# Summing the squares of the inputs on TensorE, step by step, instead of on GpSimd

## The chip, the cores and the metric

The kernel runs on the 8 cores of one Trainium2 chip, the same program on each, with no traffic between them. The metric is the device time of the slowest core, in microseconds (us).

## The reference

One layer of a streaming encoder over 1024 prompt frames and 32 sample frames. Every frame is normalised and multiplied by one wide matrix; what follows (a gated delta rule, latent attention, an output projection, a last norm) takes its inputs from that product.

```python
def rmsnorm(x, w):
    xf = x.astype(jnp.float32)
    y = xf * lax.rsqrt(jnp.mean(xf * xf, axis=-1, keepdims=True) + EPS)
    return (y * w.astype(jnp.float32)).astype(x.dtype)

# mixer_layer, D_MODEL = 2048
hproj = rmsnorm(x, ln_in_w) @ w_in
...
y = x + jnp.concatenate([o_g, o_m], axis=-1) @ w_out
```

The change touches only `mean(xf * xf)` of the first norm: for each frame the sum of 2048 squares.

## The kernel before

Each core holds 1024 frames as columns (two halves of 512, `cut(c)`), and the 2048 model dimensions as 16 steps `k` of 128 partitions. `project` computes the wide product in 49 column tiles of the weights, in the order `ORDER`. A "whole" tile takes all 1024 frames, with inputs and weights each split into a rounded high and a low part: for every `k` and half three products are accumulated (`terms`), so six matmuls of 512 columns. An "own" tile takes the core's own 133 or 136 frames only, in plain float32 (line 539).

The norm's factor is applied after the product. So the product starts at once on inputs times `ln_w`, and the sum of squares must be there only when the first tile is moved out of PSUM.

The beginning, called the front here, is the first three tiles (`FRONT`), all whole, numbered 0 to 2; tile 0 is 80 columns wide, the others 128. They run in four quarters `q` of four steps `k`. In quarters 0 to 2 the three tiles take turns at every `k` (18 matmuls a step); in the last quarter tile 0 does its four steps, then tile 1, then tile 2. Meanwhile, step by step:

- SyncE's queue loads the inputs of step k into one of three buffers (`load_x`), when the square and the low part of step k-3 are done.
- ScalarE (`split_x`) writes the high part (line 319), a copy of the own frames (line 320) and the square into one of two buffers `act_out[:, k % 2]` (line 322). Before the square it waits until GpSimd has added the square of step k-2. At set steps it also rounds a quarter of a tile's weights (`high`, line 328), of which four fit; a further one waits for TensorE to finish with the one four before (`split_used`).
- VectorE writes the low part of the inputs (line 379) and of the weights (`low`, line 385). TensorE waits for both.
- GpSimd adds the squares into `rstd_b` (lines 303 and 306), 128 partitions by 1024 frames.

After tile 0 of the last quarter `sum_squares` (lines 501 to 505) multiplies the finished `rstd_b` by a matrix of ones, which adds up the 128 partitions: two float32 matmuls of 512 columns into two PSUM banks, `side[0]` and `side[1]`. VectorE takes mean plus EPS of each half (line 438), ScalarE the root (line 336), VectorE the reciprocal and one correction step (lines 444 to 447). Then VectorE moves tiles 0 to 2 out of PSUM (lines 407 and 410).

TensorE meanwhile goes on with tiles 1 and 2, then with two own tiles, 3 and 4, that use `side` again (`ASIDE`), and then with tile 5, which needs tile 2's banks: it waits until tile 2 is moved out.

The `Ledger` gives each engine counters of what it has done; `X.wait(eng, k, "name")` makes `eng` wait until engine X has done `name` of step k.

Of the kernel before, what the change touches and what calls it, by code (L numbers as in the profile page):

```python
# [27 lines left out]
KT = D_MODEL // P  # L28
# [117 lines left out]
def project(nc, a, d, par, ident, out, stored, g_all, g_hi, g_lo, beta, eg, egl, edl, eg_in, egl_in):  # L146
# [10 lines left out]
    RAW, SPLIT, XS, HK, QUARTERS = 6, 4, 3, KT // 2, 4  # L157
# [4 lines left out]
    with ExitStack() as ctx:  # L162
        s = Space(nc, ctx, "proj")
# [7 lines left out]
        act_out = s.sb("act_out", [P, 2, T])  # L171
        rstd_b = s.sb("rstd_b", [P, T])
        cstate = s.sb("cstate", [P, QKV_TILES, PRE])
        tails = s.sb("tails", [P, QKV_TILES, PRE])
        acc = [[s.ps(f"acc{u}{c}", [P, HALF_T]) for c in range(2)] for u in range(ACC)]
        side = [s.ps(f"side{i}", [P, HALF_T]) for i in range(2)]
# [8 lines left out]
        ones, upper, strict, late = (region[:, at + P * k:at + P * k + P] for k in range(4))  # L185
# [9 lines left out]
        def acc_before(t):  # L195

            return t - 2 * ACC if FRONT <= t - ACC < FRONT + ASIDE else t - ACC

        PE = Ledger(s, "pe", p0=["p0"], p1=["p1"], q0=["h0"], q1=["h1"], q2=["h2"], side=["ssq0", "ssq1", "tok", "cum"])
        ACTS = Ledger(s, "act", x=["h", "own", "sq"], hi=["hi"], silu=["silu"], decays=["root", "alog", "beta", "e", "ln", "g_hi", "eg"])  # L200
        DVE = Ledger(s, "dve", x=["l"], lo=["lo"], e0=["e0"], e1=["e1"], conv=["state", "c0", "c1", "c2", "c3"], zero=["zero"],
                     decays=["var0", "var1", "r", "rr", "vrr", "half", "rstd", "v", "neg", "min", "max", "beta1", "beta2", "beta", "sum", "times", "g0", "g_in", "g", "g_lo", "eg_in"])
        POOL = Ledger(s, "pool", start=["ones"], sum=["sum"], tails=["tails"])
        par_in, bakr_in, bakr_back, tails_out = (s.sem(n) for n in ("par_in", "bakr_in", "bakr_back", "tails_out"))
        x_in = [s.sem(f"x_in{u}") for u in range(XS)]
        w_in = [s.sem(f"w_in{u}") for u in range(RAW)]
# [1 line left out]
        cut = lambda c: slice(HALF_T * c, HALF_T * c + HALF_T)  # L208
# [19 lines left out]
        def split_used(eng, n):  # L228

            if n >= 0:  # L230
                f, q = SPLITS[n]
                PE.wait(eng, f, ("h0", "h1", "h2", "p1")[q])

# [17 lines left out]
        def _(sp):  # L251
# [7 lines left out]
            def load_w(t, u):  # L259
# [4 lines left out]
                else:  # L264
                    PE.wait(sp, before, "p0")
                src = a["w_bakr"] if t == 0 else a["w_tiles"][t - 1]
# [29 lines left out]
        @block.gpsimd  # L296
        def _(pool):
            POOL.done(pool.memset(ones, 1.0), 0, "ones")

            for k in range(KT):  # L300
                ACTS.wait(pool, k, "sq")
                if k == 0:
                    POOL.done(pool.tensor_copy(rstd_b[:], act_out[:, 0]), 0, "sum")
                else:
                    POOL.wait(pool, k - 1, "sum")
                    POOL.done(pool.tensor_tensor(rstd_b[:], rstd_b[:], act_out[:, k % 2], ALU.add), k, "sum")  # L306
            for n, t in enumerate(conv):
                b = n % 2
                DVE.wait(pool, n, "state")
                first = T if t in nth_whole else OWN  # L310
                POOL.done(pool.tensor_copy(tails[:, tail_row(tiles[t])], pre[:, b, first:first + PRE]), n, "tails")  # L311

        @block.scalar
        def _(act):

            def split_x(k):
                act.wait_ge(x_in[k % XS], 16 * (k // XS + 1))
                ln_w = par[:, R_LN + k:R_LN + k + 1]
                ACTS.done(act.activation(hn_hi[:, k], xs[:, k % XS], ACT.Copy, scale=ln_w), k, "h")  # L319
                ACTS.done(act.activation(hn_own[:, k], xs[:, k % XS, T - OWN_Q:], ACT.Copy, scale=ln_w), k, "own")  # L320
                POOL.wait(act, k - 2, "sum")
                ACTS.done(act.activation(act_out[:, k % 2], xs[:, k % XS], ACT.Square), k, "sq")  # L322

            def high(f, q):
                t, n, i = whole[f], size(whole[f]), order(f, q)
                loaded(act, t, q // 2)
                split_used(act, i - SPLIT)
                ACTS.done(act.copy(w_hi[:, i % SPLIT, :, 0:n], raw_quarter(t, q)[:, :, 0:n]), i, "hi")  # L328

            act.wait_ge(par_in, 16)  # L330
            for k in range(KT):
                split_x(k)
                for n in SPLIT_AT.get(k, ()):
                    high(*SPLITS[n])
            DVE.wait(act, 0, "var1")
            ACTS.done(act.activation(rstd_b[:], act_out[:, 1], ACT.Sqrt), 0, "root")
            tok_v = side[1][:, 0:2 * W].rearrange("p (c x) -> p c x", x=BA)
            for t in range(N):
                b, n = t % 2, kept(t)
                f = nth_whole.get(t)  # L340
                if f is not None and FRONT - 1 <= f and f + 1 < len(whole):
                    for q in range(QUARTERS):
                        high(f + 1, q)
                if t in nth_conv:
                    DVE.wait(act, nth_conv[t], "c3")
                else:
                    moved(act, t)
                if t in nth_silu:
                    ACTS.done(act.activation(act_out[:, b, 0:n], act_out[:, b, 0:n], ACT.Silu), nth_silu[t], "silu")  # L349
                    ACTS.wait(act, nth_silu[t], "silu")  # L350
                name, j = tiles[t]
                dst = d["bakr"] if name == "bakr" else d[name][j]
                act.dma_start(dst, act_out[0:size(t), b, 0:n]).then_inc(stored[b], 16)
                if t == whole[4]:
                    act.wait_ge(bakr_in, 16 * 8)
                    ACTS.done(act.activation(alog, alog, ACT.Exp), 0, "alog")
                    PE.wait(act, 0, "tok")
                    ACTS.done(act.activation(beta[:], tok_v[:, :, 0:HEADS], ACT.Exp, scale=-1.0), 0, "beta")
                    DVE.wait(act, 0, "min")
                    ACTS.done(act.activation(e, neg, ACT.Exp), 0, "e")  # L360
                    ACTS.wait(act, 0, "e")
                    ACTS.done(act.activation(ln, e, ACT.Ln, bias=1.0), 0, "ln")
                if t == whole[6]:
                    DVE.wait(act, 0, "g")
                    ACTS.done(act.copy(g_hi[:], g_all[:]), 0, "g_hi")
                    PE.wait(act, 0, "cum")
                    for k, e_out in enumerate((eg, egl, edl)):
                        act.activation(e_out[:], side[1][:, W * k:W * k + W].rearrange("p (c h) -> p c h", h=HEADS), ACT.Exp)
                    for k, e_out in enumerate((eg_in, egl_in)):
                        last = act.activation(e_out[:], side[1][:, 3 * W + HEADS * k:3 * W + HEADS * k + HEADS], ACT.Exp)  # L370
                    ACTS.done(last, 0, "eg")

        @block.vector
        def _(dve):
# [13 lines left out]
            def move(t):  # L388
# [12 lines left out]
                else:  # L401
                    if t >= 2:
                        dve.wait_ge(stored[b], 16 * (t // 2))
                    to, scale = act_out[0:n, b, 0:frames(t)], rstd_b[0:n, T - frames(t):]
                PE.wait(dve, t, "p0")
                w0 = HALF_T if f is not None else frames(t)
# [27 lines left out]
                for n in SPLIT_AT.get(k, ()):  # L434
                    low(*SPLITS[n])
            for c in range(2):
                PE.wait(dve, 0, f"ssq{c}")
                DVE.done(dve.tensor_scalar(act_out[:, 1, cut(c)], side[c][:], 1.0 / D_MODEL, EPS, ALU.mult, ALU.add), 0, f"var{c}")
            ACTS.wait(dve, KT - 1, "sq")
            own(KT - 1, "l")  # L440
# [12 lines left out]
            for t in range(N):  # L453
                f = nth_whole.get(t)
# [35 lines left out]
        def _(pe):  # L490
# [7 lines left out]
                elif k % QK == QK - 1 and c == 1:  # L498
                    PE.done(last, f, f"h{k // QK}")

            def sum_squares():
                POOL.wait(pe, KT - 1, "sum")
                POOL.wait(pe, 0, "ones")
                for c in range(2):
                    PE.done(pe.matmul(side[c][:], ones, rstd_b[:, cut(c)], start=True, stop=True), 0, f"ssq{c}")

            for q in range(QUARTERS):

                for ks in ([[k] for k in range(QK * q, QK * q + QK)] if q < QUARTERS - 1 else [range(QK * q, QK * q + QK)]):
                    for t in range(FRONT):  # L510
                        for k in ks:
                            DVE.wait(pe, k, "l")
                            if k % QK == 0:
                                DVE.wait(pe, order(t, q), "lo")
                            for c in range(2):
                                terms(t, t, c, k)
                        if t == 0 and q == QUARTERS - 1:
                            sum_squares()
            for t in range(FRONT, N):
                f = nth_whole.get(t)  # L520
                if t < FRONT + ASIDE:
# [11 lines left out]
                else:  # L533
                    n = frames(t)
                    ACTS.wait(pe, KT - 1, "own")
                    for k in range(KT):
                        if k % HK == 0:
                            loaded(pe, t, k // HK)
                        last = pe.matmul(acc_of(t)[:, 0:n], w_raw[:, raw(t, k // HK), k % HK], hn_own[:, k, OWN_Q - n:], start=(k == 0), stop=(k == KT - 1))  # L539
                    PE.done(last, t, "p0")  # L540
                if t == whole[3]:
# [3 lines left out]
                    for j in range(TOKEN_TILES):  # L545
                        last = pe.transpose(side[1][:, BA * j:BA * j + BA], ba[:, P * j:P * j + P], ident[0:BA, 0:BA])
# [13 lines left out]
def tail_row(tile):  # L560

    name, j = tile
    return {"q": 0, "k": HEADS, "v": 2 * HEADS}[name] + j
# [1434 lines left out]
```

## Time and profile before

| | us |
|---|---|
| median of 2 runs | 1138.63 (1135.67 and 1141.6) |
| the profiled execution | 1137.33 |
| its span, from the first to the last instruction of the slowest core, core 3 | 1135.5 |
| the spans of the eight cores | 1118.6 to 1135.5 |
| TensorE busy in that span | 1029.6 (91%) |
| GpSimd busy | 185.4 (16%) |
| VectorE busy | 492.2 (43%) |
| ScalarE busy | 315.8 (28%) |

Busy time counts an instruction from its start to its end. Matmuls overlap: one begins before the row of the one before has ended, so what a matmul costs a dense stream is the distance between two starts, not the length of a row. A float32 matmul of this kernel shows as two rows, two weight loads and two matmuls. The profile abbreviates: PE is TensorE, PEld its weight loads, DVE is VectorE, ACT ScalarE, POOL GpSimd, SP SyncE.

### The profile page before, as it was taken

What the parts mean: (1) busy time and instruction counts of PE and PEld (TensorE: products, weight loads), DVE (VectorE), ACT (ScalarE), POOL (GpSimd) and SP (SyncE); (2) the same over time, 40 slices, a digit from 0 to 9 for tenths busy, and PEclk for the clock granted to TensorE, in tenths of its full rate; (3) what the DMA queues carried; (4) which work ended last, traced back from release to release, by engine and by line L of the source; (5) the groups of instructions that cost most, each with busy time, mean ns of one, the idle gap of its engine ahead of it and who ended that gap; (6) DMA issues with size and microseconds to landing.
All of it is one profiled execution on the core that took longest, in us unless ns stands there. A gap on an engine that the chain in (4) does not pass through costs nothing. (4 is left out here: it accounts for less than half of the span.)

```text
span 1135.5 us, 15698 instructions; the slowest of 8 cores (1118.6 to 1135.5 us)
## 1 busy us (share of the span) xinstructions
PE 1029.6 (91%) x6284; PEld 898.8 (79%) x6284; DVE 492.2 (43%) x996; ACT 315.8 (28%) x777; POOL 185.4 (16%) x117
## 2 busy tenths in 40 slices
PE   5989999999999999999986598999997669999895
PEld 4757888888888888888885588888897658886895
DVE  5875123343443333233222466667765852221112
ACT  5730122211111111011003355566642432221001
POOL 4630000000000000000005444444403430000000
PEclk9989999999999999999987898999999779999998
DMA  7338333343334444433356734633100840000781
GB/s 216 124 86 261 96 95 96 96 135 96 96 104 133 123 120 131 109 121 95 96 142 196 170 78 105 152 79 85 47 24 20 205 167 12 1 1 1 238 307 52
DMA packets 75367, 128.02 MB, mean 113 GB/s; under 512 B 17792, under 2 KB 50624, under 8 KB 72992
## 3 DMA queue, kind: packets, MB, share of 16 engines
q1 hardware_dynamic: 63680, 114.04, 36.0%
q10 hardware_dynamic: 11616, 12.99, 3.2%
q8 instruction: 50, 0.82, 0.3%
q14 instruction: 21, 0.17, 0.1%
HBM read 110.71 MB, written 15.20 MB: 111 GB/s over the span
## 5 line engine op out<-in xcount | busy, mean ns | idle before, releaser
L495 PE MATMUL proj_acc<-proj_hn_hi,proj_w_hi 128*128 128x512 f32 (+1 forms) x672 | 266.6, 397 | 20.2 <-DVE proj_w_lo L385 13.6
L495 PE MATMUL proj_acc<-proj_hn_lo,proj_w_hi 128*128 128x512 f32 (+1 forms) x672 | 264.0, 393 | 0.0
L495 PE MATMUL proj_acc<-proj_hn_hi,proj_w_lo 128*128 128x512 f32 (+1 forms) x672 | 264.0, 393 | 0.0
L385 DVE TENSOR_TENSOR proj_w_lo<-proj_w_raw,proj_w_hi 128x512 fp32r<-128x512 f32 (+1 forms) x84 | 70.7, 850 | 243.6 <-ACT proj_w_hi L328 243.6
L495 PEld LDWEIGHTS proj_acc<-proj_hn_hi,proj_w_hi 128*128 128x128 f32 (+1 forms) x672 | 126.1, 188 | 50.4 <-issue 15.5
L495 PEld LDWEIGHTS proj_acc<-proj_hn_hi,proj_w_lo 128*128 128x128 f32 (+1 forms) x672 | 125.9, 187 | 28.7 <-issue 1.1
L495 PEld LDWEIGHTS proj_acc<-proj_hn_lo,proj_w_hi 128*128 128x128 f32 (+1 forms) x672 | 126.2, 188 | 27.5 <-issue 0.8
L328 ACT CAST proj_w_hi<-proj_w_raw 128x512 fp32r<-128x512 f32 (+1 forms) x84 | 50.5, 611 | 266.5 <-PE proj_acc L495 211.2
L539 PE MATMUL proj_acc<-proj_hn_own,proj_w_raw 128*128 128x133 f32 (+1 forms) x832 | 100.9, 282 | 3.8 <-DMA proj_w_raw<-in_w_tiles 3.8
L539 PEld LDWEIGHTS proj_acc<-proj_hn_own,proj_w_raw 128*128 128x128 f32 x832 | 100.1, 194 | 5.2 <-issue 4.0
L311 POOL COPY proj_tails<-proj_region 128x3 f32<-128x3 f32 x24 | 4.5, 186 | 491.6 <-DVE proj_region L418 491.6
L349 ACT ACTIVATE proj_act_out<-proj_act_out 128x133 f32<-128x133 f32 (+1 forms) x40 | 24.6, 614 | 189.3 <-DVE proj_act_out L425 145.3
L425 DVE SCALAR_TENSOR_TENSOR proj_act_out<-proj_region,all_par,proj_act_out 128x1024 f32<-128x1024 f32 (+1 forms) x72 | 70.3, 976 | 2.6
L1814 PE MATMUL mixo_acc<-all_mix,mixo_ring 128*128 128x133 f32 x448 | 55.1, 282 | 0.0
L1814 PEld LDWEIGHTS mixo_acc<-all_mix,mixo_ring 128*128 128x128 f32 x448 | 53.9, 195 | 0.0
L306 POOL TENSOR_TENSOR proj_rstd_b<-proj_rstd_b,proj_act_out 128x1024 f32<-128x1024 f32 x15 | 39.1, 2608 | 24.0 <-ACT proj_act_out L322 23.4
L952 DVE TENSOR_TENSOR gdn_Y<-gdn_Y,gdn_b 128x512 f32<-128x512 f32 x32 | 22.0, 688 | 45.8 <-PE gdn_b L1162 44.9
L379 DVE SCALAR_TENSOR_TENSOR proj_hn_lo<-proj_region,all_par,proj_hn_hi 128x1024 fp32r<-128x1024 f32 x16 | 37.2, 2346 | 10.6 <-ACT proj_hn_hi L319 10.6
L1626 DVE TENSOR_TENSOR mla_pT_lo<-mla_turned,mla_pT_hi 128x512 fp32r<-128x512 f32 (+1 forms) x18 | 10.9, 645 | 67.4 <-ACT mla_pT_hi L1604 67.4
L797 POOL TENSOR_TENSOR gdn_rs<-gdn_sse,gdn_mhalf 128x16 f32<-128x16 f32 x8 | 23.2, 2903 | 100.7 <-DVE gdn_sse L956 100.6
L775 POOL TENSOR_TENSOR gdn_C<-gdn_lmat,gdn_level 128x1024 f32<-128x1024 f32 x16 | 37.7, 2355 | 5.8 <-DVE gdn_nle L964 4.8
L1657 PE MATMUL mla_scores<-keys_kv_hi,keys_ql_hi 128*128 128x512 f32 (+1 forms) x72 | 30.0, 417 | 9.3 <-PEq L1329 9.3
(290 smaller groups left out, 1526.4 us busy)
## 6 DMA issues: line engine op xcount, KB each, us to landing
proj_w_raw<-in_w_tiles SPq DMA_DIRECT2D x96, 512.0 KB, 8.1
mixo_ring<-in_w_out_tiles SPq DMA_DIRECT2D x14, 1024.0 KB, 7.4
proj_region<-in_xT SPq DMA_DIRECT2D x16, 512.0 KB, 4.5
gdn_Lrep<-scratch_blocks SPq DMA_DIRECT2D x16, 512.0 KB
scratch_k<-proj_act_out ACTq DMA_DIRECT2D x8, 512.0 KB, 7.9
scratch_v<-proj_act_out ACTq DMA_DIRECT2D x8, 512.0 KB, 6.7
gdn_kv<-scratch_k SPq DMA_DIRECT2D x8, 512.0 KB, 7.1
gdn_kv<-scratch_v SPq DMA_DIRECT2D x8, 512.0 KB, 8.6
```

Source lines behind the costliest of these rows:

```text
L306: POOL.done(pool.tensor_tensor(rstd_b[:], rstd_b[:], act_out[:, k % 2], ALU.add), k, "sum")
L328: ACTS.done(act.copy(w_hi[:, i % SPLIT, :, 0:n], raw_quarter(t, q)[:, :, 0:n]), i, "hi")
L349: ACTS.done(act.activation(act_out[:, b, 0:n], act_out[:, b, 0:n], ACT.Silu), nth_silu[t], "silu")
L379: DVE.done(dve.scalar_tensor_tensor(hn_lo[:, k], xs[:, k % XS], par[:, R_LN + k:R_LN + k + 1], hn_hi[:, k].bitcast(F32), ALU.mult, ALU.sub ...
L385: DVE.done(dve.tensor_tensor(w_lo[:, i % SPLIT, :, 0:n], raw_quarter(t, q)[:, :, 0:n], w_hi[:, i % SPLIT, :, 0:n].bitcast(F32), ALU.subtract),
L425: DVE.done(dve.scalar_tensor_tensor(y, x[:, k:k + m], taps[k], y, ALU.mult, ALU.add), i, f"c{k}")
L495: last = pe.matmul(acc_of(t, c)[0:n, :], w[:, i, k % QK, 0:n], h[:, k, cut(c)], start=(k == 0 and j == 0), stop=(k == KT - 1 and j == 2))
L539: last = pe.matmul(acc_of(t)[:, 0:n], w_raw[:, raw(t, k // HK), k % HK], hn_own[:, k, OWN_Q - n:], start=(k == 0), stop=(k == KT - 1))
L775: POOL.done(pool.tensor_tensor(C[:], lmat[:, c % 2], level[:, k:k + 1, :].to_broadcast(full), ALU.mult), c, name)
L797: POOL.done(pool.tensor_tensor(rs[:], sse[:], mhalf[:], ALU.pow), c + 2, "rs")
L1657: pe.matmul(dst, (ql_hi, ql_lo)[ww][:, k, cols], (kv_hi, kv_lo)[xx][:, k, keys], start=(k == 0 and j == 0), stop=False)
L1814: last = pe.matmul(acc[m % 4][:, 0:OWN], weights(m)[:, k], mix[:, k], start=(k == 0), stop=(k == KT - 1))
```

## The change

GpSimd no longer adds the squares. After tile 0's terms of every step `k`, TensorE itself multiplies that step's square by the matrix of ones and accumulates in `side[0]` and `side[1]` over the 16 steps: 32 float32 matmuls of 512 columns in place of 2. ScalarE's square of step k waits for TensorE's sum of step k-2, where it waited for GpSimd's. Line 438 waits, for either half, for the sum of the last step; before, it waited for each half by itself.

```diff
-        PE = Ledger(s, "pe", ..., side=["ssq0", "ssq1", "tok", "cum"])
+        PE = Ledger(s, "pe", ..., side=["tok", "cum"], sum=["sum"])
...
-        POOL = Ledger(s, "pool", start=["ones"], sum=["sum"], tails=["tails"])
+        POOL = Ledger(s, "pool", start=["ones"], tails=["tails"])
...
             POOL.done(pool.memset(ones, 1.0), 0, "ones")
-
-            for k in range(KT):
-                ACTS.wait(pool, k, "sq")
-                if k == 0:
-                    POOL.done(pool.tensor_copy(rstd_b[:], act_out[:, 0]), 0, "sum")
-                else:
-                    POOL.wait(pool, k - 1, "sum")
-                    POOL.done(pool.tensor_tensor(rstd_b[:], rstd_b[:], act_out[:, k % 2], ALU.add), k, "sum")
             for n, t in enumerate(conv):
...
-                POOL.wait(act, k - 2, "sum")
+                PE.wait(act, k - 2, "sum")
                 ACTS.done(act.activation(act_out[:, k % 2], xs[:, k % XS], ACT.Square), k, "sq")
...
             for c in range(2):
-                PE.wait(dve, 0, f"ssq{c}")
+                PE.wait(dve, KT - 1, "sum")
                 DVE.done(dve.tensor_scalar(act_out[:, 1, cut(c)], side[c][:], 1.0 / D_MODEL, EPS, ALU.mult, ALU.add), 0, f"var{c}")
...
-            def sum_squares():
-                POOL.wait(pe, KT - 1, "sum")
+            def sum_squares(k):
+                ACTS.wait(pe, k, "sq")
                 POOL.wait(pe, 0, "ones")
                 for c in range(2):
-                    PE.done(pe.matmul(side[c][:], ones, rstd_b[:, cut(c)], start=True, stop=True), 0, f"ssq{c}")
+                    last = pe.matmul(side[c][:], ones, act_out[:, k % 2, cut(c)], start=(k == 0), stop=(k == KT - 1))
+                PE.done(last, k, "sum")
...
                             for c in range(2):
                                 terms(t, t, c, k)
-                        if t == 0 and q == QUARTERS - 1:
-                            sum_squares()
+                            if t == 0:
+                                sum_squares(k)
```

## Rows read from the trace of the kernel before

**Rows 1.** Stretches, core 3: busy PE, PEld, DVE, ACT, POOL; granted clock; DMA; GB/s

```profile
20.00:40.00 20.00, 19.35 (x85) 14.53 (x84) 17.65 (x8) 13.59 (x19) 14.03 (x6) 1.00 0.48 161
...
60.00:80.00 20.00, 15.70 (x56) 9.79 (x54) 14.04 (x8) 9.30 (x12) 8.04 (x4) 0.83 0.22 65
...
200.00:600.00 400.00, 394.31 (x2092) 340.94 (x2090) 143.91 (x233) 59.00 (x99) 4.48 (x26) 0.99 0.39 114
```

**Rows 2.** TensorE in order of time, the front: start, duration, [idle before, releaser]

```profile
12.29 0.69 PE L495 MATMUL proj_acc<-proj_hn_hi,proj_w_hi 128*80 128x512 f32 x1 [12.29 <-DVE proj_w_lo L385]
...
16.58 0.40 PE L495 MATMUL proj_acc<-proj_hn_lo,proj_w_hi 128*128 128x512 f32 x1
...
22.62 0.40 PE L495 MATMUL proj_acc<-proj_hn_hi,proj_w_hi 128*80 128x512 f32 x1
...
26.77 0.40 PE L495 MATMUL proj_acc<-proj_hn_hi,proj_w_hi 128*80 128x512 f32 x1
...
33.47 0.40 PE L495 MATMUL proj_acc<-proj_hn_hi,proj_w_lo 128*128 128x512 f32 x1
34.52 0.47 PE L495 MATMUL proj_acc<-proj_hn_hi,proj_w_hi 128*128 128x512 f32 x1 [0.65 <-DVE proj_w_lo L385]
...
52.04 0.47 PE L495 MATMUL proj_acc<-proj_hn_hi,proj_w_hi 128*128 128x512 f32 x1 [0.66 <-DVE proj_w_lo L385]
...
68.51 0.40 PE L495 MATMUL proj_acc<-proj_hn_hi,proj_w_lo 128*80 128x512 f32 x1
72.75 0.71 PE L495 MATMUL proj_acc<-proj_hn_hi,proj_w_hi 128*80 128x512 f32 x1 [3.84 <-DVE proj_hn_lo L379]
...
78.36 1.88 PE L505 MATMUL proj_side<-proj_rstd_b,proj_region 128*128 128x512 f32 x4
...
80.31 0.40 PE L495 MATMUL proj_acc<-proj_hn_lo,proj_w_hi 128*128 128x512 f32 x1
```

**Rows 3.** VectorE in order of time, beside and without a GpSimd addition

```profile
11.08 1.06 DVE L385 TENSOR_TENSOR proj_w_lo<-proj_w_raw,proj_w_hi 128x320 fp32r<-128x320 f32 x1 [0.24 <-ACT proj_w_hi L328]
...
29.07 0.69 DVE L385 TENSOR_TENSOR proj_w_lo<-proj_w_raw,proj_w_hi 128x512 fp32r<-128x512 f32 x1 [1.52 <-ACT proj_w_hi L328]
30.13 1.28 DVE L379 SCALAR_TENSOR_TENSOR proj_hn_lo<-proj_region,all_par,proj_hn_hi 128x1024 fp32r<-128x1024 f32 x1 [0.36 <-ACT proj_hn_hi L319]
31.88 2.50 DVE L385 TENSOR_TENSOR proj_w_lo<-proj_w_raw,proj_w_hi 128x512 fp32r<-128x512 f32 x1 [0.47 <-ACT proj_w_hi L328]
...
69.33 6.68 DVE L379 SCALAR_TENSOR_TENSOR proj_hn_lo<-proj_region,all_par,proj_hn_hi 128x1024 fp32r<-128x1024 f32 x2
```

**Rows 4.** GpSimd in order of time

```profile
10.76 1.04 POOL L303 COPY proj_rstd_b<-proj_act_out 128x1024 f32<-128x1024 f32 x1 [9.82 <-ACT proj_act_out L322]
...
31.42 2.41 POOL L306 TENSOR_TENSOR proj_rstd_b<-proj_rstd_b,proj_act_out 128x1024 f32<-128x1024 f32 x1 [4.95 <-ACT proj_act_out L322]
...
69.26 5.66 POOL L306 TENSOR_TENSOR proj_rstd_b<-proj_rstd_b,proj_act_out 128x1024 f32<-128x1024 f32 x2 [0.41 <-ACT proj_act_out L322]
```

**Rows 5.** ScalarE in order of time, one step with a cast

```profile
63.45 0.62 ACT L328 CAST proj_w_hi<-proj_w_raw 128x512 fp32r<-128x512 f32 x1 [6.84 <-PE proj_acc L495]
63.97 1.15 ACT L319 ACTIVATE proj_hn_hi<-proj_region,all_par 128x1024 fp32r<-128x1024 f32 x1
...
65.33 1.04 ACT L322 ACTIVATE proj_act_out<-proj_region 128x1024 f32<-128x1024 f32 x1
```

**Rows 6.** VectorE after the sum

```profile
79.42 0.69 DVE L438 TENSOR_SCALAR proj_act_out<-proj_side 128x512 f32<-128x512 f32 x1 [3.42 <-PE proj_side L505]
80.28 0.69 DVE L438 TENSOR_SCALAR proj_act_out<-proj_side 128x512 f32<-128x512 f32 x1 [0.17 <-PE proj_side L505]
...
93.29 0.69 DVE L407 TENSOR_TENSOR proj_act_out<-proj_acc,proj_rstd_b 80x512 f32<-80x512 f32 x1
93.90 0.68 DVE L410 TENSOR_TENSOR proj_act_out<-proj_acc,proj_rstd_b 80x512 f32<-80x512 f32 x1
```

**Rows 7.** TensorE at the end of the front: tile 5's first matmul

```profile
100.75 0.47 PE L495 MATMUL proj_acc<-proj_hn_hi,proj_w_hi 128*128 128x512 f32 x1 [2.32 <-DVE proj_act_out L407]
```

More of the change, by code:

```diff
@@ L197, in acc_before @@
             return t - 2 * ACC if FRONT <= t - ACC < FRONT + ASIDE else t - ACC
-        PE = Ledger(s, "pe", p0=["p0"], p1=["p1"], q0=["h0"], q1=["h1"], q2=["h2"], side=["ssq0", "ssq1", "tok", "cum"])
+        PE = Ledger(s, "pe", p0=["p0"], p1=["p1"], q0=["h0"], q1=["h1"], q2=["h2"], side=["tok", "cum"], sum=["sum"])
         ACTS = Ledger(s, "act", x=["h", "own", "sq"], hi=["hi"], silu=["silu"], decays=["root", "alog", "beta", "e", "ln", "g_hi", "eg"])
```

## The prediction

> **What bounds the kernel now.** I read the stretches first. From 20 to 40 us TensorE is busy 19.35 of 20 us at granted clock 1.00, and from 200 to 600 us 394 of 400 [rows 1]. Two things follow. Work added to TensorE in the front lengthens it one for one, unless it fills one of TensorE's waits. And what the front loses is not won back later, as TensorE has no slack there. From 60 to 80 us it is busy only 15.7, at a mean granted clock of 0.83: there the waits are.
>
> Then TensorE in order of time [rows 2]. Its first matmul starts at 12.29. The first ten starts span 4.29 us, 0.43 each; later one step of 18 matmuls takes 26.77 - 22.62 = 4.15 us, 0.23 each. The first rate is that of 1.2 GHz, the second that of 2.4. So the front is a stream with a slow start and three gaps that can be priced, each as the distance between two starts less the normal one:
> - at 34.52 it waits for a weight quarter's low part: 1.05 - 0.23 = 0.82 us. the same wait, idle 0.66, stands at 52.04, so 1.6 us for the two;
> - in the last quarter, from 68.51 to 78.36, it does 13 matmuls in 9.85 us, where 13 x 0.23 = 3.0 would do: 6.8 us go into waits for the inputs' low part of steps 14 and 15 and into the half rate that TensorE returns with (stretch 60 to 80, clock 0.83).
>
> Why VectorE is late shows in its rows. The weights' low part took 0.69 us alone and 2.50 beside an addition of GpSimd, which ran from 31.42 to 33.83 [rows 3, 4]: VectorE's instruction ended at 34.38, 0.55 after GpSimd's. The inputs' low part took 1.28 alone; the two of steps 14 and 15 took 6.68 together, beside GpSimd's last two additions (5.66) [rows 3, 4]. So GpSimd's additions, off the path by themselves, hold VectorE up, and VectorE holds TensorE.
>
> **The change part by part.** *The added sums.* TensorE's old sum, two float32 matmuls of 512 columns by the ones, shows as four rows from 78.36; the second of the matmuls after it starts at 80.31 [rows 2]. Less one normal distance the pair takes 80.31 - 78.36 - 0.23 = 1.72 us, at the full rate. It is the same operation, with the same weights and columns, as each of the new ones, and rows of the split products stand before and after it, so a change between the two kinds of matmul is in the price. There are 16 pairs for one: +15 x 1.72 = +25.8 us. One of them (step 0) falls into the slow start; as the slow stretch ends by time, its loss is spent on other work and is counted already.
>
> *The removed additions.* VectorE's instructions go back to 0.69 and 1.28. Do TensorE's gaps go with them? A step of TensorE now takes 4.15 + 1.72 = 5.9 us in the first three quarters, and in the last, on tile 0, 6 x 0.23 + 1.72 = 3.1. ScalarE's step with a cast took 0.52 + 1.36 + 1.04 = 2.9 [rows 5], VectorE's 1.28 + 0.69 = 2.0: both are shorter. All 8.4 us (1.6 + 6.8) are won back: -8.4.
>
> *The new wait.* ScalarE's square of step k waits for TensorE's sum of step k-2. Queued behind it are that square, the casts of weights, and the high part of step k+1; VectorE's low parts wait for these, TensorE for VectorE's, and SyncE's load of step k+3's inputs for the square. The tightest place is the last quarter, where TensorE's steps are shortest. From the end of the sum of step 12, ScalarE does the square of 14 (1.04) and the high part of 15 (1.15), VectorE the low part (1.28): 3.5 us. TensorE comes to step 15 after terms, sum, terms, sum: 2 x 3.1 = 6.2. The cover is 2.7 us, and beyond it every us of delay is one of TensorE's. The square of 15 waits for the sum of 13 (3.1 on), so it ends by 4.4 with the copy and hand-overs, where TensorE wants it at 7.6. In earlier quarters the lead is two steps of 5.9. So I cost this wait at nothing. GpSimd's queue holds nothing else until the first convolution tile, so emptying it moves nothing.
>
> *The start.* Line 385's first instruction (320 columns) took 1.06 us beside GpSimd's copy, which ends at 11.80 [rows 3, 4]. By 0.69 for 512 columns it would take some 0.45 (an estimate). TensorE starts on its end: -0.6 (bounds -0.6 and 0).
>
> *The end.* Line 438's first half no longer starts when its own matmul ends (79.42) but with the second, 0.86 later at 80.28 [rows 6]; two VectorE instructions of that size follow each other at 0.61 (93.29 to 93.90), so the pair ends 0.6 later. Tile 5 waits for what VectorE does afterwards (2.32 idle, to 100.75) [rows 7], so this counts: +0.6. Tiles 1 to 4 cover the rest of that chain as before.
>
> The sum: 25.8 - 8.4 - 0.6 + 0.6 = +17.4 us. The ones' last matmul, which ended near 80.1, would end near 96.9; tile 5 would start near 118.2. Against the profiled execution: 1137.33 + 17.4 = 1154.7, 1.8 of it outside the span as before (1137.33 - 1135.5). The profiled time lies 1.3 below the median of the two runs, which are 5.9 apart. Added to the median itself, 17.4 gives 1156.0. A difference under 2% (22.8 us) is what a measurement of this kernel can't tell from no change, and 17 us is below that.
>
> *A rule against it.* The granted clock was 1.00 in the dense stretch 20 to 40 us, with the same program on all eight cores, and 0.99 from 200 to 600 us [rows 1]. The Trainium skill, "TensorE: Matmul & The Clock Gate", Part 1, warns that a peak-current limiter takes a whole die to 13/16 of the clock once three of its cores run dense matmuls. By that, this kernel's front would read 0.81 already; it does not, so the trace disagrees for the split products, and the sum stays. Whether the float32 sums, denser still, would bring it on, no row shows; that is a rival below.
>
> **The rivals.**
> - *The gaps don't come back.* If TensorE waits as long as before, now for the ScalarE that waits for it, the added sums are paid in full: 25.8 - 0.6 + 0.6 = +25.8, 1163.1, slower by 2.2%. For it: the new wait ties ScalarE, VectorE and SyncE's loads to TensorE, where they were tied by weight slots only (ScalarE's 6.84 idle before a cast, [rows 5]). Against: the 2.7 us of cover. It decides where hand-overs and loads make the 3.5 us longer than 6.2.
> - *The sums are cheaper.* If a float32 matmul by ones cost what a split product costs (0.23 x 2 a pair), 15 x 0.46 = 6.9 in place of 25.8: 1135.8, no change. Against: the four rows at 78.36 are this operation.
> - *The front is not passed on in full.* A later wait may absorb part: TensorE is idle 5.7 of 400 us from 200 to 600 [rows 1]. At most that: 1149.
> - *The clock.* A denser front may be granted less. At the lowest mean that these stretches show, 0.83 [rows 1], its 85 us from 11.7 to 96.9, without a gap, would take 1/0.83 as long: +17.4 more, 1172. Against: where the front is dense now, it is granted 1.00; the 0.83 comes with TensorE's idle time. The limiter rule above speaks for it; by its figure the addition would be an estimated 85 x 3/13 = 19.6 us.
>
> **How the numbers follow.** The forecast 1154.7 has 0.78. Its own range is 1150 to 1160: the start (0.6), up to 2.7 us of gaps that stay, the runs' spread of some 3 to either side. Gaps that stay have 0.10, cheaper sums 0.03, a front absorbed in part 0.07, the clock 0.02. The range 1147 to 1163 takes in the absorbed front and nearly the unwon gaps. Of the chances, slower by over 2% (above 1161.4) takes the unwon gaps, the clock and nothing of the forecast's range: 0.12. Faster by over 2% would need 1115.9, below anything the terms allow: 0.01. Within 2%: 0.87.
>
> **What would show it.** Each step right: 64 rows of the ones' matmuls, a pair 1.72 us from start to next start; lines 379 and 385 at 1.28 and 0.69 throughout; no gap in TensorE from its start (11.7) to the last sum (96.9), and the granted clock 1.00 in the stretch 60 to 80; tile 5 near 118 with some 2.9 idle before it; later stages of the same length. Wrong: gaps before line 495 named for line 379 or before the ones for ScalarE's squares (the new wait binds), a pair away from 1.72, a clock below 1.00 in the front, or a tile 5 that is 17 later and an end that is not.

## The result and the profile after

| | before | after |
|---|---|---|
| median, us | 1138.37 (10 runs) | 1156.38 (11 runs) |
| ratio of after to before | | 1.0158, 95% interval 1.0129 to 1.0187 |
| the profiled execution, us | 1137.33 | 1155.94 |
| its spans over the eight cores | 1118.6 to 1135.5 | 1134.2 to 1154.1 |

The forecast was 1154.7. The change costs 18 us, 1.6%: a loss that is clear of noise and smaller than 2%. Each ratio compares undisturbed runs on one chip, while the medians of the table are over all runs, with disturbed ones such as the changed kernel's 1263.48 us, in which the cores of one die had a mean granted clock of 0.82 to 0.84.

The stretches of the changed kernel's slowest core, core 7 (columns as in [rows 1]: busy PE, PEld, DVE, ACT, POOL, granted clock, DMA share, GB/s):

```profile
20.00:40.00 20.00, 20.00 (x74) 12.98 (x73) 7.02 (x7) 9.92 (x15) 0.00 (x0) 1.00 0.56 159
...
60.00:80.00 20.00, 20.00 (x76) 13.03 (x75) 4.61 (x5) 7.75 (x12) 0.00 (x0) 1.00 0.36 105
80.00:100.00 20.00, 20.00 (x73) 12.42 (x72) 7.78 (x8) 10.05 (x12) 0.00 (x0) 1.00 0.24 50
...
200.00:600.00 400.00, 400.00 (x2096) 344.24 (x2095) 146.92 (x239) 60.54 (x99) 4.29 (x23) 1.00 0.41 115
```

From 60 to 80 us TensorE is busy all the time at 1.00, where it was busy 15.7 of 20 us at 0.83 [rows 1]; from 20 to 96 us all eight cores read so. VectorE's busy time in the stretch 20 to 40 fell from 17.65 to 7.02 us. Now TensorE in order of time:

```profile
11.11 0.69 PE L487 MATMUL proj_acc<-proj_hn_hi,proj_w_hi 128*80 128x512 f32 x1 [11.11 <-DVE proj_w_lo L377]
...
20.23 1.88 PE L497 MATMUL proj_side<-proj_act_out,proj_region 128*128 128x512 f32 x4
...
22.18 0.40 PE L487 MATMUL proj_acc<-proj_hn_lo,proj_w_hi 128*128 128x512 f32 x1
...
26.12 1.88 PE L497 MATMUL proj_side<-proj_act_out,proj_region 128*128 128x512 f32 x4
...
94.32 1.88 PE L497 MATMUL proj_side<-proj_act_out,proj_region 128*128 128x512 f32 x4
...
96.27 0.40 PE L487 MATMUL proj_acc<-proj_hn_lo,proj_w_hi 128*128 128x512 f32 x1
...
117.31 0.65 PE L487 MATMUL proj_acc<-proj_hn_hi,proj_w_hi 128*128 128x512 f32 x1 [2.93 <-DVE proj_act_out L402]
```

A pair takes 22.18 - 20.23 - 0.23 = 1.72 us, a step 26.12 - 20.23 = 5.89. Between the first matmul and tile 5 at 117.31 no row of TensorE names a releaser: the gaps of [rows 2] at 34.52, 52.04 and 68.51 are gone. The sum ends at 96.27 - 0.23 = 96.0.

VectorE's two lines, by line (duration in ns, least, median, most):

```profile
L371 DVE SCALAR_TENSOR_TENSOR proj_hn_lo<-proj_region,all_par,proj_hn_hi x16: 1283/1285/1286, 9.0 to 89.0; 128x1024 fp32r<-128x1024 f32 x16
```

```profile
L377 DVE TENSOR_TENSOR proj_w_lo<-proj_w_raw,proj_w_hi x12: 492/692/693, 10.5 to 83.1; 128x512 fp32r<-128x512 f32 x8, 128x320 fp32r<-128x320 f32 x4
```

Never held: compare 2.50 and 6.68 for two in [rows 3]. ScalarE does wait, but nobody waits for it:

```profile
28.04 1.06 ACT L314 ACTIVATE proj_act_out<-proj_region 128x1024 f32<-128x1024 f32 x1 [3.49 <-PE proj_side L497]
...
86.90 1.06 ACT L314 ACTIVATE proj_act_out<-proj_region 128x1024 f32<-128x1024 f32 x1 [2.47 <-PE proj_side L497]
```

The waits come to 25.6 us in ten squares, and TensorE stands still for none of them. At the tightest place, step 15, the low part is ready at 90.3; TensorE comes to it when the sum of step 14 ends, at 91.21 + 1.72 = 92.9. The cover is 2.6 us.

```profile
89.03 1.28 DVE L371 SCALAR_TENSOR_TENSOR proj_hn_lo<-proj_region,all_par,proj_hn_hi 128x1024 fp32r<-128x1024 f32 x1 [3.58 <-ACT proj_hn_hi L311]
```

```profile
91.21 1.88 PE L497 MATMUL proj_side<-proj_act_out,proj_region 128*128 128x512 f32 x4
```

The other cores agree. Averaged over the eight cores, tile 5's first matmul moved from 101.6 to 117.6 us, the last own matmul of the projection from 593.5 to 610.5, the spans from 1127.4 to 1144.4: 16.0, 17.0 and 16.9. So nearly all of the difference is made in the front, and it is carried to the end. Of the 1.0 us between the first two, 0.8 arises right behind the wait before tile 5: TensorE falls to the half rate there on all eight cores, where it did so on four before, and the first 24 matmuls of tile 5 take 7.1 us on average where they took 6.4.

### The profile page after: what moved, and what is told of

Same layout as the page of the kernel before. It is cut to its first block and busy times, and to the rows that moved or that the text cites. A ratio compares the mean times of both kernels' runs of the same rounds, so it can differ in the third digit from the quotient of the medians.

```text
span 1154.1 us, 15802 instructions; the slowest of 8 cores (1134.2 to 1154.1 us)
## 1 busy us (share of the span) xinstructions
PE 1048.8 (91%) x6344; PEld 906.2 (79%) x6344; DVE 463.4 (40%) x996; ACT 317.4 (27%) x777; POOL 144.4 (13%) x101
## 5 line engine op out<-in xcount | busy, mean ns | idle before, releaser
L487 PE MATMUL proj_acc<-proj_hn_hi,proj_w_hi 128*128 128x512 f32 (+1 forms) x672 | 271.1, 403 | 14.0 <-DVE proj_w_lo L377 11.1
L377 DVE TENSOR_TENSOR proj_w_lo<-proj_w_raw,proj_w_hi 128x512 fp32r<-128x512 f32 (+1 forms) x84 | 56.6, 682 | 267.6 <-ACT proj_w_hi L320 267.6
L532 PEld LDWEIGHTS proj_acc<-proj_hn_own,proj_w_raw 128*128 128x128 f32 x832 | 97.6, 190 | 4.1 <-issue 2.3
L991 DVE TENSOR_TENSOR gdn_prod<-gdn_Lrep,gdn_x 128x8 f32<-128x8 f32 (+14 forms) x120 | 27.1, 226 | 21.0 <-DMA gdn_Lrep<-scratch_blocks 17.7
L1155 PE MATMUL gdn_b<-gdn_Y,gdn_C 128*128 128x128 f32 x256 | 32.8, 284 | 0.0
```

The costliest lines, as they stand in the source:

```text
L377: DVE.done(dve.tensor_tensor(w_lo[:, i % SPLIT, :, 0:n], raw_quarter(t, q)[:, :, 0:n], w_hi[:, i % SPLIT, :, 0:n].bitcast(F32), ALU.subtract),
L487: last = pe.matmul(acc_of(t, c)[0:n, :], w[:, i, k % QK, 0:n], h[:, k, cut(c)], start=(k == 0 and j == 0), stop=(k == KT - 1 and j == 2))
L991: DVE.done(dve.tensor_tensor(prod[:, :, AT[i]:AT[i] + i], Lrep[:, i, :, 0:i], x[:, :, 0:i], ALU.mult), c, f"m{i}")
L1155: last = pe.matmul(bank(at(phase, c, g))[:, h], lhsT[:, f], rhs[:, f], start=True, stop=True)
```

## The experiments

One number serves all of them: the front's length, from TensorE's first matmul to tile 5's first, on the profiled core and as the mean of the eight cores of the same execution. Before it was 100.75 - 12.29 = 88.5 us on the profiled core ([rows 2, 7]), after 117.31 - 11.11 = 106.2. That core, core 3, had the shortest front of its eight (88.5 to 91.1 us), and the profiled core differs from kernel to kernel, so the mean is the surer measure.

| kernel | front, profiled core, us | front, mean of eight, us | ratio to before (95%) |
|---|---|---|---|
| before | 88.5 | 89.7 | 1 |
| after | 106.2 | 106.4 | 1.0158 (1.0129 to 1.0187) |
| no additions, no sums | 81.8 | 81.6 | 0.9917 (0.9879 to 0.9955) |
| after, GpSimd's additions kept | 107.3 | 106.4 | 1.0114 (1.0063 to 1.0166) |
| after, every sum twice | 134.3 | 133.4 | 1.0377 (1.0324 to 1.0430) |
| VectorE adds | 84.0 | 84.2 | 0.9950 (0.9917 to 0.9983) |
| after, sums in one pass | 88.7 | 88.7 | 0.9976 (0.9946 to 1.0005) |
| after, one square buffer | 111.4 | 111.6 | 1.0211 (1.0153 to 1.0269) |

**No additions.** What do GpSimd's additions cost by themselves?

```diff
-            for k in range(KT):
-                ACTS.wait(pool, k, "sq")
-                ...
...
-                POOL.wait(act, k - 2, "sum")
+                ACTS.wait(act, k - 2, "sq")
...
-  ... side[c][:], 1.0 / D_MODEL, EPS ...
+  ... side[c][:], 1.0 / P, EPS ...
...
-                POOL.wait(pe, KT - 1, "sum")
+                ACTS.wait(pe, KT - 1, "sq")
...
-  ... pe.matmul(side[c][:], ones, rstd_b[:, cut(c)], ...
+  ... pe.matmul(side[c][:], ones, act_out[:, 1, cut(c)], ...
```

> The kernel before without GpSimd's additions, and with no sums put in their place: TensorE's one pair of ones' matmuls takes the square of the last step alone (and line 438 divides by 128 instead of 2048), so the sum over the other 15 steps is left out. It prices what GpSimd's additions cost by holding VectorE up. Theory of the prediction (the gaps come from VectorE's instructions being held while GpSimd adds): lines 379 and 385 at 1.28 and 0.69 throughout, the two gaps of 0.82 gone, the start 0.6 earlier, and in the last quarter only what ScalarE's own pace leaves (about 1.4 of the 6.8 us): some 7.6 us faster, 1130.8. Rival (the gaps come from ScalarE's casts and the loads, GpSimd is a bystander): the last quarter's wait stays, 1136 to 1138.

Measured 0.9917, 9 us (5 to 14) faster. In TensorE's order of time only the last quarter keeps gaps:

```profile
11.08 0.69 PE L488 MATMUL proj_acc<-proj_hn_hi,proj_w_hi 128*80 128x512 f32 x1 [11.08 <-DVE proj_w_lo L378]
...
66.37 0.46 PE L488 MATMUL proj_acc<-proj_hn_hi,proj_w_hi 128*80 128x512 f32 x1 [0.40 <-DVE proj_hn_lo L372]
...
68.66 0.47 PE L488 MATMUL proj_acc<-proj_hn_hi,proj_w_hi 128*80 128x512 f32 x1 [0.67 <-DVE proj_hn_lo L372]
...
92.88 0.47 PE L488 MATMUL proj_acc<-proj_hn_hi,proj_w_hi 128*128 128x512 f32 x1 [2.69 <-DVE proj_act_out L400]
```

By starts these two gaps are 0.80 - 0.23 and 1.07 - 0.23, 1.4 us together, the 1.4 expected. The rest of the 8.4 us was GpSimd's doing: while TensorE's steps are short, its additions do delay the front, and through VectorE, as no square of ScalarE in the trace of before names a wait for GpSimd. This kernel is also what a free sum would give. Against it the added sums cost 106.2 - 81.8 = 24.4 us of front (24.8 by the means), not 18.

**GpSimd's additions kept** beside TensorE's sums.

```diff
+            for k in range(KT):
+                ACTS.wait(pool, k, "sq")
+                ... POOL.done(pool.tensor_tensor(rstd_b[:], rstd_b[:], act_out[:, k % 2], ALU.add), k, "gsum")
...
                 PE.wait(act, k - 2, "sum")
+                POOL.wait(act, k - 2, "gsum")
...
                 PE.wait(dve, KT - 1, "sum")
+                POOL.wait(dve, KT - 1, "gsum")
```

> The changed kernel with GpSimd's additions put back beside TensorE's sums (their result is not used). TensorE keeps its longer steps, VectorE is held up again. If the 8.4 us were won back because GpSimd is gone, the gaps return: about 8 us over the changed kernel, 1164 to 1165. If they were won back because TensorE, now 5.9 us a step and 3.1 in the last quarter, comes later to everything it waited for, VectorE at its held pace (3.4 and 2.5 us) is still in time: only the start's 0.6 returns, 1157. I expect the second: the cover would be there whether or not GpSimd adds.

Measured 1.0114, an interval that overlaps that of the change (1.0158), and far below the 1.023 that returned gaps would give. VectorE's line 385 in the front, then one addition of GpSimd with the low part beside it:

```profile
L385 DVE TENSOR_TENSOR proj_w_lo<-proj_w_raw,proj_w_hi x12: 677/2161/2449, 10.4 to 84.7; 128x512 fp32r<-128x512 f32 x8, 128x320 fp32r<-128x320 f32 x4
```

```profile
83.96 2.40 POOL L305 TENSOR_TENSOR proj_rstd_b<-proj_rstd_b,proj_act_out 128x1024 f32<-128x1024 f32 x1 [3.69 <-ACT proj_act_out L322]
```

```profile
84.72 2.19 DVE L385 TENSOR_TENSOR proj_w_lo<-proj_w_raw,proj_w_hi 128x512 fp32r<-128x512 f32 x1 [0.77 <-ACT proj_w_hi L328]
```

And the stretch in which the longest gap stood before:

```profile
60.00:80.00 20.00, 20.00 (x77) 13.41 (x76) 9.91 (x6) 8.52 (x12) 9.33 (x4) 1.00 0.27 85
```

VectorE is held again (2161 ns in the median against 692; the instruction shown ends at 86.91, 0.55 after GpSimd's, as in the kernel before), and TensorE is busy 20.00 of 20 us all the same. The gaps went because TensorE comes later to what it waits for. That GpSimd stopped was not needed. By the means the front is as long as the changed kernel's, 106.4, and only the start returns, as expected: TensorE's first matmul comes at 11.8, where it came at 11.2. The profiled core's front is 1.1 longer because its slow start lasted longer: step 0's pair of sums took 3.44 us there, half rate throughout, and 2.37 in the changed kernel:

```profile
14.26 3.61 PE L506 MATMUL proj_side<-proj_act_out,proj_region 128*128 128x512 f32 x4
...
17.93 0.40 PE L496 MATMUL proj_acc<-proj_hn_lo,proj_w_hi 128*128 128x512 f32 x1
```

```profile
13.73 2.53 PE L497 MATMUL proj_side<-proj_act_out,proj_region 128*128 128x512 f32 x4
...
16.33 0.40 PE L487 MATMUL proj_acc<-proj_hn_lo,proj_w_hi 128*128 128x512 f32 x1
```

**Every sum twice.**

```diff
+                for again in range(2):
                     for c in range(2):
-  ... start=(k == 0), stop=(k == KT - 1))
+  ... start=(k == 0 and again == 0), stop=(k == KT - 1 and again == 1))
...
-  ... side[c][:], 1.0 / D_MODEL, EPS ...
+  ... side[c][:], 0.5 / D_MODEL, EPS ...
```

> The changed kernel with every step's pair of ones' matmuls done twice (and half the factor in line 438). If the front is TensorE's alone and passes to the end one for one, 16 further pairs at 1.72 us add 27.5: 1183.9, 4.0% over the kernel before. If later waits absorb part of a longer front, less; if the gaps are still being filled, less too.

Measured 1.0377; 1.040 lies inside its interval.

```profile
11.54 0.68 PE L487 MATMUL proj_acc<-proj_hn_hi,proj_w_hi 128*80 128x512 f32 x1 [11.54 <-DVE proj_w_lo L377]
...
145.88 0.47 PE L487 MATMUL proj_acc<-proj_hn_hi,proj_w_hi 128*128 128x512 f32 x1 [2.92 <-DVE proj_act_out L402]
```

The front grew by 134.3 - 106.2 = 28.1 us for 16 pairs, 1.76 each; by the means 27.0, 1.69 each. A front that is TensorE's alone takes every further matmul at its full price of about 1.72. The first 15 pairs, 25.8 us by that price, cost 17.7 us of front (16.7 by the means): the rest filled time that TensorE had lost to its waits before.

**VectorE adds**, with nothing more on TensorE.

```diff
-            for k in range(KT):
-                ACTS.wait(pool, k, "sq")
-                ...
...
-                POOL.wait(act, k - 2, "sum")
+                DVE.wait(act, k - 2, "sqsum")
...
+            def add_square(k):
+                ACTS.wait(dve, k, "sq")
+                own(k - 1, "sqsum")
+                ... DVE.done(dve.tensor_tensor(rstd_b[:], rstd_b[:], act_out[:, k % 2], ALU.add), k, "sqsum")
...
                 split_x(k)
                 for n in SPLIT_AT.get(k, ()):
                     low(*SPLITS[n])
+                if k >= 1:
+                    add_square(k - 1)
+            add_square(KT - 1)
...
-                POOL.wait(pe, KT - 1, "sum")
+                DVE.wait(pe, KT - 1, "sqsum")
```

> The kernel before with the additions on VectorE instead of GpSimd (1.23 us each by the rows of its other 1024-column operations with two inputs), one pair of ones' matmuls at the end as before. Nothing is added to TensorE and nothing shares with GpSimd. VectorE's step takes 1.28 + 0.69 + 1.23 = 3.2 us, under TensorE's 4.15, so the two gaps of 0.82 go and the start is 0.6 earlier; in the last quarter, where TensorE takes 1.4 a step, VectorE's 3.2 leave gaps of some 3.6 us in place of 6.8: about 5.4 faster, 1133. Rival (VectorE becomes the bound of the front, as additions queue ahead of the low parts TensorE waits for): 1138 or more.

Measured 0.9950, faster than both kernels: 6 us (2 to 9) under before, 2.1% under the change (1.0158 over 0.9950). An addition on VectorE, and the gaps that TensorE keeps:

```profile
65.41 1.22 DVE L430 TENSOR_TENSOR proj_rstd_b<-proj_rstd_b,proj_act_out 128x1024 f32<-128x1024 f32 x1
```

```profile
11.22 0.68 PE L499 MATMUL proj_acc<-proj_hn_hi,proj_w_hi 128*80 128x512 f32 x1 [11.22 <-DVE proj_w_lo L378]
...
67.88 0.46 PE L499 MATMUL proj_acc<-proj_hn_hi,proj_w_hi 128*80 128x512 f32 x1 [1.74 <-DVE proj_hn_lo L372]
...
70.21 0.46 PE L499 MATMUL proj_acc<-proj_hn_hi,proj_w_hi 128*80 128x512 f32 x1 [0.72 <-DVE proj_hn_lo L372]
...
95.17 0.47 PE L499 MATMUL proj_acc<-proj_hn_hi,proj_w_hi 128*128 128x512 f32 x1 [2.33 <-DVE proj_act_out L400]
```

By starts the gaps of the last quarter are 1.9 and 0.9 us, and 1.0 more before the ones' pair: 3.8, where 3.6 was expected. VectorE had the room: without GpSimd beside it, its additions take 1.22 us where GpSimd's took 2.4 (rows of the kernel with additions kept).

**Sums in one pass** for steps 0 to 13.

```diff
+        ones_r = hn_hi[:, KT - 1, 0:P]
+        square = lambda k: hn_lo[:, k % 2 + KT - 2] if k < KT - 2 else act_out[:, k % 2]
...
+                if k == KT - 1:
+                    PE.wait(act, KT - 3, "sum")
                 ACTS.done(act.activation(hn_hi[:, k], xs[:, k % XS], ACT.Copy, scale=ln_w), k, "h")
...
-  ... act.activation(act_out[:, k % 2], xs[:, k % XS], ACT.Square) ...
+  ... act.activation(square(k), xs[:, k % XS], ACT.Square) ...
...
+            ACTS.done(act.copy(ones_r, ones), 0, "ones_r")
...
                 ACTS.wait(dve, k, "h")
+                if k >= KT - 2:
+                    PE.wait(dve, k - 2, "sum")
...
-  ... pe.matmul(side[c][:], ones, act_out[:, k % 2, cut(c)], ...
+  ... pe.matmul(side[c][:], ones_r if k < KT - 2 else ones, square(k)[:, cut(c)], ...
```

> The changed kernel with the sums of steps 0 to 13 in the form of the split products: ScalarE rounds the squares as it rounds the high parts, the ones are rounded too, and the squares lie in space that the low parts of steps 14 and 15 take later (so these two low parts, and the high part of step 15, wait for sums 12 and 13). Steps 14 and 15 stay float32. If the change's cost is the price of the float32 form, a pair takes 0.46 us where it took 1.72, 14 x 1.26 = 17.6 us go, and the time is that of the kernel before, 1138 to 1139. If it is something that any added matmul brings (a switch between weights, the new wait), most of the 18 us stay. The shorter steps of the last quarter (1.9 us) leave ScalarE and VectorE about 0.4 us of cover for step 15, so a gap below 1 us may show there.

Measured 0.9976, no change from before, and 1.8% under the change. A pair and its neighbours, then the front's two ends:

```profile
41.30 0.62 PE L506 MATMUL proj_side<-proj_hn_lo,proj_hn_hi 128*128 128x512 f32 x2
41.77 0.40 PE L496 MATMUL proj_acc<-proj_hn_hi,proj_w_hi 128*128 128x512 f32 x1
```

```profile
9.99 0.68 PE L496 MATMUL proj_acc<-proj_hn_hi,proj_w_hi 128*80 128x512 f32 x1 [9.99 <-DVE proj_w_lo L386]
...
98.71 0.47 PE L496 MATMUL proj_acc<-proj_hn_hi,proj_w_hi 128*128 128x512 f32 x1 [2.90 <-DVE proj_act_out L411]
```

A pair takes 41.77 - 41.30 = 0.47 us and shows as two rows, not four; 14 pairs at 1.25 less make 17.5, and the front shrank by 106.2 - 88.7 = 17.5 (17.7 by the means). So the 18 us are the price of the float32 form, not of having TensorE add. No gap showed for step 15.

**One square buffer**, a test of how the cover of the new wait was worked out.

```diff
-                PE.wait(act, k - 2, "sum")
-  ... act.activation(act_out[:, k % 2], xs[:, k % XS], ACT.Square) ...
+                PE.wait(act, k - 1, "sum")
+  ... act.activation(act_out[:, 1], xs[:, k % XS], ACT.Square) ...
...
-  ... pe.matmul(side[c][:], ones, act_out[:, k % 2, cut(c)], ...
+  ... pe.matmul(side[c][:], ones, act_out[:, 1, cut(c)], ...
```

> The changed kernel with one buffer for the squares instead of two: ScalarE's square of step k waits for TensorE's sum of step k-1. By the way the cover was worked out in the prediction, it runs out in three places: the cast for tile 2 in the second and third quarter (square 1.04, cast 0.62, low part 0.69 and hand-overs 0.25 after the sum, where TensorE comes in 1.39: 1.2 us each) and the low part of step 14 (about 4.2 us after the sum of 12, where TensorE comes in 3.1: 1.1 us). So three gaps in TensorE of some 3.5 us in all, 1160, a line 379 or 385 named as the releaser; everywhere else none. If the cover was larger than I think, no gaps; if the wait costs more than its length, gaps at every step (16 x 1 us, 1172).

```profile
19.82 0.47 PE L487 MATMUL proj_acc<-proj_hn_hi,proj_w_hi 128*128 128x512 f32 x1 [1.09 <-DVE proj_w_lo L377]
...
44.68 0.47 PE L487 MATMUL proj_acc<-proj_hn_hi,proj_w_hi 128*128 128x512 f32 x1 [1.08 <-DVE proj_w_lo L377]
...
69.54 0.47 PE L487 MATMUL proj_acc<-proj_hn_hi,proj_w_hi 128*128 128x512 f32 x1 [1.08 <-DVE proj_w_lo L377]
...
95.94 0.46 PE L487 MATMUL proj_acc<-proj_hn_hi,proj_w_hi 128*80 128x512 f32 x1 [0.89 <-DVE proj_hn_lo L371]
```

The three expected gaps are there: 1.25 us each by starts at 44.68 and 69.54, about 1.1 at 95.94. A fourth, at 19.82, was overlooked: the same cast of tile 2's weights, in the first quarter. Together 4.8 us; the front is 5.2 longer (5.1 by the means). The ratio 1.0211 is 0.5% above the change's, 6 us, but its interval is 0.6% to either side: it is the rows that show these gaps, not the total.

## Why the prediction was right, and where it was not

*What bounds the kernel.* Confirmed by the doubled sums: 28.1 us of front (27.0 by the means) for 27.5 of matmuls, and 3.8% of the whole where that run's text expected 4.0.

*The price of a pair.* 1.72 forecast, 1.72 in the rows after. It came from the one instance that the trace of before held, with other matmuls on both sides. The Trainium skill, "FP8 and Floating Point Precision", TensorE Precision Notes, says that true float32 takes four passes through the array. The rows agree: 1.72 us for two matmuls of four passes is 0.215 a pass, near the 0.23 of a split product's matmul, and the rounded pair took 0.47, 0.235 a matmul.

Step 0's pair, priced like the others, took 2.37 us in the slow start. The text took the slow stretch to end by time and so counted nothing more for that. By the starts of TensorE's rows it did last alike, some 4 us, in the kernels before and after, but some 6 with the additions kept, where that pair took 3.44.

*The removed additions.* The size held for the profiled cores: 25.8 + 0.6 - 17.7 = 8.7 us came back, 8.4 forecast. Averaged over the eight cores it was more, 9.6. The forecast read its gaps from core 3; on five other cores a fourth gap of 0.35 to 1.5 us stands near 17 us, and on four the half rate reaches into the old pair of sums. The reason was half wrong. The text let the gaps go "with" GpSimd, because VectorE returns to 0.69 and 1.28, and then checked that ScalarE's and VectorE's steps are shorter than TensorE's. Only the second counts: with the additions kept and VectorE held at 2.2 to 2.5 us, TensorE had no gap either. Both ways of losing them exist, but they don't add up: without additions and without sums 6.7 us of the front go (8.1 by the means); with the sums the gaps are covered whoever adds.

The hold itself the Trainium skill, "SBUF — State Buffer", Who interferes with whom, describes as an exclusive lock: a VectorE instruction with two inputs in SBUF contends with a GpSimd instruction that reads SBUF for ports that the two engines share. The rows fit it: 0.69 alone, up to 2.45 beside a GpSimd addition of 2.40.

*The new wait.* Right at nothing, and for the reason given: ScalarE waits 25.6 us, TensorE none of it, and the cover at step 15 was 2.6 us, 2.7 forecast. The way to judge it, the producer's chain against TensorE's time to the next use, also gave the size of three gaps out of four with one buffer, and missed one place.

*The start.* 0.6 forecast. From line 385's start to TensorE's first matmul it took 12.29 - 11.08 = 1.21 us before ([rows 2, 3]); after:

```profile
10.47 1.21 DVE L377 TENSOR_TENSOR proj_w_lo<-proj_w_raw,proj_w_hi 128x320 fp32r<-128x320 f32 x2 [0.23 <-ACT proj_w_hi L320]
```

11.11 - 10.47 = 0.64, so 0.57 less. (The two instructions of 320 columns took 1.21 together, where they take 1.66 beside GpSimd's copy in the kernel with additions kept.) Averaged over the eight cores TensorE's first matmul came 0.7 earlier, at 11.2 where it was 11.9. On the profiled cores, 3 before and 7 after, it came 1.2 earlier; the other half is that line 385's input was there 0.6 sooner (11.08, then 10.47), which no run ties to the change.

*The end.* +0.6 forecast. From the sum's end to tile 5 it took 100.75 - 80.08 = 20.67 before, with 80.31 - 0.23 = 80.08 from [rows 2], and 117.31 - 96.04 = 21.27 after: +0.60 (0.5 by the means). The wait before tile 5 is 2.93, forecast 2.9.

*What the sum left out.* The half rate behind that longer wait, 0.8 us on average, has no term in it. With every term averaged over the cores, 25.8 - 9.6 - 0.7 + 0.5 + 0.8 = 16.8, where the spans moved by 16.9. That the forecast's 17.4 is this near is partly luck: it had the waits 1.2 too small and this cost 0.8 too small, and the two errors work against each other. The text also held a difference under 2% to be beyond measurement; the interval of 0.3% to either side tells 1.6% from none.

*The rivals.* Gaps that don't come back, and a clock below 1.00 in the front, are refuted by the rows after; a front absorbed later, by the doubled sums and by the 17.0 us that both the projection's end and the spans moved by. "The sums are cheaper" named the right lever, a split product's price, for a form that the change does not use; the one-pass kernel gave what that rival worked out, no change from before.

*The limiter.* In the profiled execution of the changed kernel the granted clock read 1.00 from 20 to 96 us on all eight cores, with the float32 sums in the stream. The rule that the prediction took from the Trainium skill, "TensorE: Matmul & The Clock Gate", Part 1, by which it would read 0.81 there, did not show.

## What to carry to other kernels

Work moved onto the engine that bounds a stage costs its full price less the time that engine stands idle in that stage; price the operation by an instance in the trace, in its own number format, and look whether an idle engine could take it instead: VectorE, busy 8.3 of 20 us (20 to 40) in the kernel without additions, took it, and the kernel became 0.5% faster than before. When a slow helper makes the bounding engine wait, making that engine slower hides the wait as well as removing the helper does; only a run with the helper kept tells the two apart. A new wait is judged at its tightest place by the producer's chain against the consumer's next need, and every place where that chain meets a need has to be listed.

## What the runs showed that was not expected

The same addition of 1024 columns takes 2.40 us on GpSimd with no VectorE instruction beside it, and 1.22 on VectorE. In the kernel with additions kept, VectorE does nothing from 28.4 to 34.5 us:

```profile
30.78 2.40 POOL L305 TENSOR_TENSOR proj_rstd_b<-proj_rstd_b,proj_act_out 128x1024 f32<-128x1024 f32 x1 [3.48 <-ACT proj_act_out L322]
```

The clock after a wait differs between cores. Before tile 5 of the kernel before, waits of 2.32 to 2.49 us brought the half rate on cores 1, 3, 4 and 7, and waits of 2.47 to 2.59 left cores 0, 2, 5 and 6 at the full rate, so the length of the wait alone does not tell. Core 6, with the longest:

```profile
101.77 0.47 PE L495 MATMUL proj_acc<-proj_hn_hi,proj_w_hi 128*128 128x512 f32 x1 [2.59 <-DVE proj_act_out L407]
```

In the changed kernel cores 7 and 2 both stood idle there, for 2.93 and 2.92 us. On core 7 the next starts are 0.45 (117.31 to 117.76) and 0.43 apart, the half rate at once; on core 2 the next three matmuls start 0.30, 0.24 and 0.38 after the one before them, and the half rate (0.42) comes from 118.55 on. Core 7, then core 2:

```profile
117.76 0.63 PE L487 MATMUL proj_acc<-proj_hn_lo,proj_w_hi 128*128 128x512 f32 x1
118.19 0.63 PE L487 MATMUL proj_acc<-proj_hn_hi,proj_w_lo 128*128 128x512 f32 x1
```

```profile
117.63 0.47 PE L487 MATMUL proj_acc<-proj_hn_hi,proj_w_hi 128*128 128x512 f32 x1 [2.92 <-DVE proj_act_out L402]
117.93 0.40 PE L487 MATMUL proj_acc<-proj_hn_lo,proj_w_hi 128*128 128x512 f32 x1
118.17 0.58 PE L487 MATMUL proj_acc<-proj_hn_hi,proj_w_lo 128*128 128x512 f32 x1
118.55 0.63 PE L487 MATMUL proj_acc<-proj_hn_hi,proj_w_hi 128*128 128x512 f32 x1
118.97 0.63 PE L487 MATMUL proj_acc<-proj_hn_lo,proj_w_hi 128*128 128x512 f32 x1
```
